# Final LayerNorm of a decoder layer: statistics of 11 of 16 tiles on ScalarE instead of VectorE, and no tile on GpSimd

## The reference, cut to what the change touches

One decoder layer for 2048 tokens of width 1024: token mixing, then a routed mixture of experts, each followed by a residual sum and a LayerNorm. The change touches only the last LayerNorm.

## Time and profile before

| what | value |
|---|---|
| median of three runs | 3274.16 us |
| the profiled execution's own time | 3276.66 us |
| its span in the trace | 3274.9 us |
| first load of the final stage issued | 3198.61 us |
| VectorE starts on tile 0, on tile 1 | 3201.97, 3207.45 us |
| last store issued | 3271.95 us |
| VectorE, ScalarE, GpSimd busy from 3200 us on | 64.5, 9.2, 26.5 us |
| one square root on ScalarE, 128x1 | 0.29 us |

### The profile page before, as it was taken

The page is one execution under the profiler, slowest core; times in us unless marked ns, Lnnn a source line. Parts: engine busy times, 40 slices in busy tenths (PEclk is TensorE's granted clock), DMA queues, the critical chain, the costliest instruction groups (busy, mean ns, idle before and its releaser), DMA issues. The chain is left out here.

```text
span 3274.9 us, 60231 instructions
## 1 busy us (share of the span) xinstructions
PE 2987.0 (91%) x17292; PEld 2145.6 (66%) x17293; DVE 2061.8 (63%) x3375; ACT 1051.0 (32%) x1718; POOL 1054.3 (32%) x1352
## 2 busy tenths in 40 slices
PE   7988999899989998968799999999999999999980
PEld 3436554655475447546688888888777888888770
DVE  1284778677867686655466675667666666565647
ACT  0122222222222223221244353445444444444421
POOL 2002031203020302015344444454455444444543
PEclk8989999999999999978899999999999999999995
DMA  8421221032103210143777788778888788788865
GB/s 303 178 80 46 110 97 58 2 116 91 58 2 116 106 42 2 62 151 67 212 226 230 218 267 233 230 225 279 253 255 245 234 238 247 204 248 226 258 139 218
DMA packets 113791, 537.92 MB, mean 164 GB/s; under 512 B 15572, under 2 KB 15700, under 8 KB 93066
## 3 DMA queue, kind: packets, MB, share of 16 engines
q1 hardware_dynamic: 55420, 342.92, 27.9%
q0 software_dynamic: 55888, 188.58, 24.9%
q10 hardware_dynamic: 2368, 4.81, 0.4%
HBM read 408.19 MB, written 128.07 MB: 164 GB/s over the span
## 5 line engine op out<-in xcount | busy, mean ns | idle before, releaser
L537 PE MATMUL bank<-arena 128*128 128x512 f32 x1344 | 592.5, 598 | 8.5 <-DVE arena L1015 8.5
L1561 PE MATMUL bank<-w_high,xt_high 128*128 (+1 forms) x1416 | 568.8, 402 | 32.1 <-DVE xt_low L1763 31.2
L1561 PE MATMUL bank<-w_high,xt_low 128*128 (+1 forms) x1416 | 556.7, 393 | 0.0
L1561 PE MATMUL bank<-w_low,xt_high 128*128 (+1 forms) x1416 | 554.9, 392 | 0.0
L537 PEld LDWEIGHTS bank<-arena 128*128 128x128 f32 x1344 | 254.1, 192 | 327.1 <-issue 314.6
L1801 DVE SCALAR_TENSOR_TENSOR yo<-bank,list_w,g2p 128x512 f32<-128x512 f32 x320 | 225.4, 746 | 262.6 <-PE bank L1579 134.3
L1744 DVE TENSOR_TENSOR w_low<-raw,w_high (+1 forms) x260 | 306.1, 1221 | 101.1 <-ACT w_high L1665 99.9
L1986 POOL DMA_INDIRECT y_acc<-yo,sidx x176 | 311.4, 1769 | 82.2 <-POOL sidx L1984 82.2
L1579 PE MATMUL bank<-w_high,ht_high 128*128 (+1 forms) x704 | 295.4, 420 | 42.9 <-issue 23.5
L1561 PEld LDWEIGHTS bank<-w_high,xt_high 128*128 128x128 f32 x1416 | 268.4, 190 | 88.7 <-issue 37.1
L1665 ACT ACTIVATE w_high<-raw (+1 forms) x260 | 260.2, 1052 | 151.0 <-issue 134.6
(11 more groups left out here) (454 smaller groups left out, 4568.6 us busy)
## 6 DMA issues: line engine op xcount, KB each, us to landing
raw<-in_w SPq DMA_DIRECT2D x65, 2048.0 KB, 10.7
raw<-in_w SPq DMA_DIRECT2D x65, 1024.0 KB, 6.7
arena<-in_w_in SPq DMA_DIRECT2D x28, 1536.0 KB, 7.7
wout<-in_w_mod SPq DMA_DIRECT2D x8, 2048.0 KB, 9.3
arena<-in_w_mod SPq DMA_DIRECT2D x4, 2048.0 KB, 11.0
arena<-in_xt SPq DMA_DIRECT2D x4, 2048.0 KB, 11.5
factors<-in_x SPq DMA_DIRECT2D x16, 512.0 KB, 12.1
u_rows<-tmp SPq DMA_DIRECT2D x16, 512.0 KB, 2.6
```

The source lines that it names most:

```text
L537: mm = pe.matmul(bank[n % 4][:, :], wb[g % 2][:, c, (n % GRP) * P:(n % GRP + 1) * P], ut[:, c, :], start=(c == 0), stop=(c == DC - 1))
L1561: mm = pe.matmul(bank[2 + q][:, :], xt_p[q][xp][:, k, :], w13p[wp][:, bass.ds(par * DC + k, 1), :].rearrange("p a n -> p (a n)"), start=(k ...
```

```diff
-    AWAY = [1, 5, 9, 12]
...
+    OWN = [0, 1, 5, 9, 13]
+    scrap = sb(fin, "scrap", [P, D])
+    tile_moments = sem("tile_moments")
...
         @block.scalar
         def _(act):
             for b in range(NT):
-                act.wait_ge(tile_stats, b + 1)
-                act.activation(fs[:, b, 14:15], fs[:, b, 13:14], ACT.Sqrt, bias=epsc[:, 0:1]).then_inc(tile_std, 1)
-                if b in AWAY:
-                    act.wait_ge(tile_shift, AWAY.index(b) + 1)
-                    act.activation(xa[:, b, :], xa[:, b, :], ACT.Identity, bias=fs[:, b, 12:13],
-                                   scale=fs[:, b, 15:16]).then_inc(away_normed, 1)
-
-        @block.gpsimd
-        def _(pool):
-            pool.wait_ge(ln_loaded, 32)
-            for k, b in enumerate(AWAY):
-                pool.wait_ge(away_normed, k + 1)
-                pool.tensor_tensor(xa[:, b, :], xa[:, b, :], ln2g[:, :], ALU.mult).then_inc(away_scaled, 1)
-                pool.wait_ge(away_scaled, k + 1)
-                pool.tensor_tensor(xa[:, b, :], xa[:, b, :], ln2b[:, :], ALU.add).then_inc(away_done, 1)
+                f = lambda i: fs[:, b, i:i + 1]
+                if b in OWN:
+                    act.wait_ge(tile_stats, OWN.index(b) + 1)
+                    act.activation(f(14), f(13), ACT.Sqrt, bias=epsc[:, 0:1]).then_inc(tile_std, 1)
+                    continue
+                k = 3 * (b - sum(a < b for a in OWN))
+                act.wait_ge(rows_in[b], 16)
+                act.activation(scrap[:, :], xa[:, b, :], ACT.Copy, accum_out=f(0)).then_inc(tile_moments, 1)
+                act.wait_ge(tile_moments, k + 1)
+                act.activation(f(12), f(0), ACT.Copy, scale=-1.0 / D).then_inc(tile_moments, 1)
+                act.wait_ge(tile_moments, k + 2)
+                act.activation(scrap[:, :], xa[:, b, :], ACT.Square, bias=f(12), accum_out=f(1)).then_inc(tile_moments, 1)
+                act.wait_ge(tile_moments, k + 3)
+                act.activation(f(14), f(1), ACT.Sqrt, bias=epsc[:, 0:1], scale=1.0 / D).then_inc(tile_std, 1)
...
             def normalise(b):
                 x = xa[:, b, :]
-                dve.wait_ge(tile_stats, b + 1)
-                if b in AWAY:
+                if b in OWN:
+                    dve.wait_ge(tile_stats, OWN.index(b) + 1)
+                else:
                     dve.wait_ge(tile_std, b + 1)
-                    dve.wait_ge(own, step(dve.reciprocal(fs[:, b, 15:16], fs[:, b, 14:15])))
-                    dve.scalar_tensor_tensor(out=fs[:, b, 12:13], in0=fs[:, b, 12:13], scalar=-1.0, in1=fs[:, b, 15:16],
-                                             op0=ALU.mult, op1=ALU.mult).then_inc(tile_shift, 1)
-                    return
+
                 dve.wait_ge(own, step(dve.scalar_tensor_tensor(out=x, in0=x, scalar=fs[:, b, 12:13], in1=ln2g[:, :],
-                                                               op0=ALU.subtract, op1=ALU.mult)))
+                                                               op0=ALU.subtract if b in OWN else ALU.add, op1=ALU.mult)))
...
-            stats(0)
+            for b in OWN[:2]:
+                stats(b)
             dve.wait_ge(ln_loaded, 32)
             for b in range(NT):
-                if b + 1 < NT:
-                    stats(b + 1)
+                if b + 2 in OWN:
+                    stats(b + 2)
                 normalise(b)
```

More of the change, by code:

```diff
@@ L2074, in _ @@
             for b in range(NT):
-                if b in AWAY:
-                    continue
-                sp.wait_ge(tile_done, b + 1 - sum(a < b for a in AWAY))
+                sp.wait_ge(tile_done, b + 1)
                 sp.dma_start(t["out"][b * P:(b + 1) * P, :], xa[:, b, :]).then_inc(rows_out, 16)
-                if b - 2 in AWAY:
-                    sp.wait_ge(away_done, AWAY.index(b - 2) + 1)
-                    sp.dma_start(t["out"][(b - 2) * P:(b - 1) * P, :], xa[:, b - 2, :]).then_inc(rows_out, 16)
             sp.wait_ge(rows_out, 16 * NT)
```

## The result

| | before | after |
|---|---|---|
| median of 18 runs each, taken side by side | 3294.79 us | 3279.39 us |
| lowest to highest | 3267.76 to 3308.16 us | 3249.61 to 3291.8 us |
| mean of the 18 | 3289.1 us | 3274.1 us |
| profiled execution, span in the trace | 3274.9 us | 3280.2 us |
| final stage in the trace, first load issued to the end | 76.3 us | 61.3 us |

The ratio is 0.9942, with a 95% interval of 0.992 to 0.9964: the changed kernel is faster by 19 us, with 12 to 26 us covered. The two profiled executions alone would say slower by 5 us (3274.9 against 3280.2). Both the gain and the scatter have to be explained.

The account below looks back on a forecast made before the run. The prediction took VectorE to bound the final stage: 15.8 + 9.9 - 9.4 = 16.3 us off, nearer 15 by the chain of waits, giving 3259 us, range 3252 to 3269.

Parts of the forecast that it names:

- The statistics: Final stage, VectorE: the statistics of 11 tiles leave it, 1.44 us each, taking 15.8 us off.
- GpSimd's slowing: Final stage: two wide VectorE operations slowed by GpSimd's products over 12 tiles; 9.9 us go once GpSimd is idle.
- The four tiles that VectorE takes over: Final stage: scaling and shifting the four former GpSimd tiles adds 9.4 us to VectorE.
- the chain of waits: Final stage: the same saving counted along the waits, where operations overlap by 0.1 us, gives nearer 15 us than 16.3.
- ScalarE's pace: Final stage: ScalarE needs about 3.1, perhaps 3.5 us a tile, with about 4.1 available, so stays just off the path.
- The rival: Final stage: Square and Sqrt need different tables, a ScalarE tile takes 5.7 us, time about 3277 us; held unlikely.

## Why the saving was right and the predicted time wrong

**The main cause.** The final LayerNorm is bound by VectorE, and the change takes about 15.5 us off VectorE's chain there, because ScalarE makes the statistics of 11 tiles beside it. The stage went from 76.3 to 61.3 us in the first pair of traces, from 76.5 to 60.3 in the second; counted from the arrival of the second tile, from 67.4 or 67.5 to 52.0 or 52.1 in both. With the expert stage cut short and GpSimd already idle, putting the 11 tiles' statistics on ScalarE took the stage from 76.0 to 60.3 us. The forecast had taken off 15.2 us (3274.16 to 3259); the mechanism and its size held.

**The statistics.** I counted 1.44 us for each of 11 tiles, 15.8 us in all. Measured alone it was 15.7 us by the whole stage and 15.4 from the second tile's arrival.

**GpSimd's slowing.** I put 9.9 us of VectorE's time down to GpSimd's products running beside it. With the products narrowed to one column, and nothing else changed, VectorE's two wide operations went from 1871 and 1467 ns to 1284 and 1235 on average, and the stage lost 9.95 us.

**The four tiles that VectorE takes over.** I counted 9.4 us. It was 9.8: from the second tile's arrival the stage takes 57.6 us with GpSimd's products narrowed and 67.4 us with GpSimd idle and the four tiles on VectorE. That cancels the 9.9 us gained: with the statistics unmoved, taking GpSimd out changed the stage by 0.5 us, of which 0.4 is the earlier arrival of the second tile. So the idle GpSimd was not worth anything by itself. It had been busy for 26.5 us to spare VectorE 9.8, and had cost it 9.9. By these measured terms the saving is 15.4 + 9.9 - 9.8 = 15.5 us; my sum of 16.3 was 0.8 too high, and I had lowered it towards 15 by the chain of waits.

**ScalarE's pace.** I estimated 3.1 to 3.5 us a tile for ScalarE's statistics, and that it must stay under about 4.1 to be ready in time. It was 2.88 us: wide passes of 1.04 and 1.15 us instead of the 1.24 I took, and 0.19 us for reading out each sum. VectorE never waited for it, and the last tile's root was started 4.9 us before VectorE took up that tile. The rival, two table loads per tile and a time near 3277, did not happen: the stage has one load of 1283 ns, with Square, Copy and Sqrt behind it. The Trainium skill, "ScalarE: Activation LUTs", Table sets: the hidden batching unit, says that cheap functions (relu, copy, identity, abs) stand in every table set beside one expensive one. If Square is taken as one of them, it needs no reload beside Sqrt, and the trace agrees with its single load.

**The step that failed: the time I subtracted from.** I took 15.2 us from 3274.16 us, the median of three runs, and drew 3252 to 3269 around the result. Those three runs reached from 3269 to 3295, and I treated that as small. Over 18 runs the kernel before has a median of 3294.79 us, 20.6 us higher: more than the whole effect. Of all 54 timed runs of it six were at or below 3274.16 us. Subtracting the same 15.2 from the median of the 18 gives 3279.6, and 3279.39 was measured. So close a fit is luck: the saving in the whole time is only known to lie between 12 and 26 us. The range should have been as wide as the 26 us between the three runs, on top of the uncertainty of the saving.

**Where the scatter comes from.** From the first to the last block, the expert loop took 1536.5, 1548.6, 1565.6 and 1566.0 us in four traces of unchanged code, and VectorE's wait for GpSimd to free the output buffer was 145, 173, 265 and 252 us: long where the loop was long. With 148 of its 160 blocks left out, four runs spread over 5.5 us instead of 31. So most of it arises in the expert blocks; what makes one execution slower is open.

**What is left of the ratio.** The ratio of the times, 0.9942, is 19 us at its centre and 12 to 26 us in its interval, and the 15.5 us of the final stage lie inside. The means of the first 18 runs differ by 15.0 us, those of a second set of ten by 18.3. With the expert stage cut short the kernels differ by 17.0 us, of which 16.2 are the stage. In the traces the expert loop also begins 3 to 9 us earlier in kernels whose final stage gives GpSimd nothing to do, although the code up to there is the same, and TensorE's clock returns earlier in them in the first token block. I can't say if the few microseconds more are the change's or chance.

## What to carry to other kernels

Before you subtract a small saving from a measured time, compare the spread of the runs with it: here one trace of each kernel said 5 us slower while the stage in question was 15 us shorter, so read the stage's own length and cut the noisy stage out for the test. An engine that helps can cost its neighbour as much as it takes over (GpSimd took 9.8 us of work off VectorE and slowed it by 9.9); look at the mean duration of the same instruction with and without the helper running. The helper that paid was ScalarE, which ran beside VectorE without touching its durations (1.28 us for the second wide operation with it and without), though it needed 2.88 us for what VectorE does in 1.44.

## What the hardware showed that I had not expected

- The VectorE operations that met a GpSimd product were not slowed in proportion. They ended about 1.1 us after GpSimd's did, however early they had started (3.05 and 1.93 us long, 1.28 and 1.23 alone). One that had started 0.06 us before the product kept its 1.23 us, and a statistics instruction in the same place its 0.68 us.
- It works the other way too: a GpSimd product of one column took 1.28 us where a wide VectorE operation started with it, and 0.19 us where none ran.
- An accumulating ScalarE pass brings an instruction of its own that reads out the sum, 0.19 us each, 22 of them here.
- After the same 9.5 us of idleness TensorE's granted clock returned to full at about 211 us in one trace and near 220 us in another; between the same two copies of ScalarE that made 22.5 against 26.4 us, in a stage that the change does not touch.
- One tile's arrival moves the final stage. The second tile was ready 8.8, 9.1 and 9.0 us after the first load was issued in three traces of the kernel before, and 9.3, 8.2 and 8.3 us in three of the changed kernel, full and cut together. That is why the changed kernel's stage is 61.3 us in one trace and 60.3 in two: from that arrival on it took 52.0, 52.1 and 52.0 us.
